# The prologue of a two-layer decoder trunk: another way to the first norm, and other PSUM banks for gates and one panel

## The diff under test

- The squares leave the loop over tiles: `add_squares`, `sum_pair` and ScalarE's two squares of a tile go. After the loop ScalarE squares `x_tok` itself, eight instructions of 128 x 1024 with `accum_out` to one column each. `first_norm` takes the root of these on SBUF.
- Gate sums go to `mps`; gate products follow their tile's transposes by three steps instead of two, and the gate weights are split after the low parts of tile 0 instead of before.
- Panel 1's weights get their high part from ScalarE after tile 5, the low part from GpSimd; it waits for no take. Panel 2 goes to `aps[:, 2:4]` and waits for none; panel 3 waits for panel 1's takes. The root's broadcast moves from the fourth weight tile of panel 1 to the first of panel 2.
- `gate_transposes` stands between the halves of panel 6 instead of 5, and `broadcast_rows` after panel 6; nothing stands between it and the mixing.
- The sixteen 4 x 128 subtractions become two of 4 x 1024 behind the loop of the maxima; takes move.
- Bias and lambda loads stand behind the second panel's load on SP; what VectorE does with them, and some constants, stand ahead of the root.

The diff, cut:

```diff
# SP
             load_x(1, NT)
-            ... gbias (two) and lam dma_starts
                 panel(0)
                 sp.wait_ge(gate_split, 1)
                 panel(1)
+                ... gbias (two) and lam dma_starts
# GpSimd
-            split(1, 1, 1, first=True, piece=PIECE)
+            low_part(1, 1, panel0_hi, 1)
# TensorE
 def half_panel(..., taken=None, weights=None, to=None):
+                to = dps[:, half] if to is None else to
-                pe.wait_ge(evac, 2 * g + half - 1 if taken is None else taken)
+                if taken != 0:
+                    pe.wait_ge(evac, 2 * g + half - 1 if taken is None else taken)
-            for s in range(NT + 2):
+            for s in range(NT + GATE_LAG):          # GATE_LAG = 3
...
-                        last = nc.tensor.matmul(dps[both, half], w_hi[:, 0, d, both], rh, ...)
+                        last = nc.tensor.matmul(mps[both, half], w_hi[:, 0, d, both], rh, ...)
-                    if s % 2 == 1:
-                        sum_pair((s - 3) // 2)
-            half_panel(G_MIX[0], G_MIX[0] % 2, 0, *one, hooks={3: lambda: broadcast_rstd(0)})
-            half_panel(G_MIX[0], G_MIX[0] % 2, 1, *one)
+            g = G_MIX[0]
+            for half in range(2):
+                half_panel(g, g % 2, half, *one, taken=0)
+            for half in range(2):
+                half_panel(g + 1, (g + 1) % 2, half, *one, taken=0, to=aps[:, 2 + half],
+                           hooks={0: lambda: broadcast_rstd(0)} if half == 0 else {})
+            for half in range(2):
+                half_panel(g + 2, g % 2, half, *one, taken=3 + half)
-            panels(G_MIX[0], G_MIX[0] % 2, 4, *one, skip=1)
-            half_panel(G_MIX[0] + 4, (G_MIX[0] + 4) % 2, 0, *one)
+            panels(G_MIX[0], G_MIX[0] % 2, 5, *one, skip=3)
+            half_panel(G_MIX[0] + 5, (G_MIX[0] + 5) % 2, 0, *one)
             gate_transposes()
-            half_panel(G_MIX[0] + 4, (G_MIX[0] + 4) % 2, 1, *one)
+            half_panel(G_MIX[0] + 5, (G_MIX[0] + 5) % 2, 1, *one)
             pe.wait_ge(gates_ready, 1)
             broadcast_rows(0)
-            panels(G_MIX[0], G_MIX[0] % 2, 6, *one, skip=5)
# ScalarE, in the loop over d
-                if d % 2 == 1 and d >= 3: ... (waits for the sums)
-                for half in range(2):
-                    last = nc.scalar.activation(squares_of(d)[:, half], h[:, d, cuts[half]], ACT.Square)
-                last.then_inc(sq_ready, 1)
+                if d == 5:
+                    act.wait_ge(w_ld[1], 16)
+                    nc.scalar.activation(w_hi[:, 1], w_raw[:, 1], ACT.Copy).then_inc(panel0_hi, 1)
+            for n in range(NB):
+                last = nc.scalar.activation(x_tok[:, n], x_tok[:, n], ACT.Square, accum_out=small[:, 4, n:n + 1])
+            last.then_inc(ss_done, 1)
# VectorE
-                if s >= 2 and s % 2 == 0:
-                    add_squares(s // 2 - 1)
-            norm(0)
+            ... lambda products, constants, bias scaled (from behind the root)
+            first_norm()
-            mlstm_takes(0, 0, 16)
+            mlstm_takes(0, 0, 32)
             dve.wait_ge(gate_act, 1)
             ... running sums, addition
-            mlstm_takes(0, 16, 24)
+            mlstm_takes(0, 32, 40)
             for c in range(NB):
                 ... maximum of the chunk, one-column subtraction
-                if c == 5:
+                if c == 3:
                     mlstm_takes(0, 40, 48)
-                ... two 4 x 128 subtractions, takes at c == 1, 4 and 7
+            ... the two subtractions, 4 x 1024 each
+            mlstm_takes(0, 48, 56)
             nc.vector.tensor_tensor(g_afloor, g_nb, g_m, ALU.subtract).then_inc(gate_dve, 1)
```

More of the change, by code:

```diff
@@ L554, in _ @@
             load_x(1, NT)
[L555 to L558, removed]
             m_w, a_w = m_w_in[0], a_w_in[0]
@@ L654, in first_inputs @@
                 panel(1)
+                for j in range(2):
+                    sp.dma_start(gbias[32 * j:32 * j + MH, 0:1],
+                                 m_b[0, MH * j:MH * (j + 1)].rearrange("(p t) -> p t", t=1)).then_inc(const_ld, 16)
+                sp.dma_start(lam[:, :, :], a_lam[0].partition_broadcast(P)).then_inc(const_ld, 16)
                 sp.wait_ge(xt_copied, 4)
@@ L1170, in _, with half_panel @@
         def _(pe):
-            def half_panel(g, slot, half, hi, lo, ready=None, base=0, hooks={}, order=range(NT), taken=None, weights=None):
+            def half_panel(g, slot, half, hi, lo, ready=None, base=0, hooks={}, order=range(NT), taken=None, weights=None,
+                           to=None):
+                to = dps[:, half] if to is None else to
                 wh, wl = (w_hi[:, slot], w_lo[:, slot]) if weights is None else weights
@@ L1182, in half_panel @@
                     rh, rl = piece(hi, k, half), piece(lo, k, half)
-                    nc.tensor.matmul(dps[:, half], wh[:, k], rh, start=(n == 0), stop=False)
-                    nc.tensor.matmul(dps[:, half], wl[:, k], rh, start=False, stop=False)
-                    last = nc.tensor.matmul(dps[:, half], wh[:, k], rl, start=False,
+                    nc.tensor.matmul(to, wh[:, k], rh, start=(n == 0), stop=False)
+                    nc.tensor.matmul(to, wl[:, k], rh, start=False, stop=False)
+                    last = nc.tensor.matmul(to, wh[:, k], rl, start=False,
                                             stop=(n == NT - 1))
@@ L1425, in other_panels @@
                     panels(g + 2 * i, g % 2, 2, *y)
[L1428 to L1435, removed]
             pe.wait_ge(const_ok, 4)
-            for s in range(NT + 2):
+            for s in range(NT + GATE_LAG):
                 if s < NT:
@@ L2443, in norm, with first_norm @@
                 rsqrt_of_twice(v, rstd[:, :], t).then_inc(rstd_ready, 1)
[L2444 to L2447, removed]
+            def first_norm():
+                dve.wait_ge(ss_done, 1)
+                v, t = small[:, 5], small[:, 6]
+                ch.link(nc.vector.tensor_scalar(v, small[:, 4], 0.5 / D, 0.5 * EPS, ALU.mult, ALU.add))
+                rsqrt_of_twice(v, rstd[:, :], t).then_inc(rstd_ready, 1)
+                dve.wait_ge(bc_done, 1)
+                nc.vector.tensor_copy(rstd_bc[:, 0], aps[:, 0])
+                ch.link(nc.vector.tensor_copy(rstd_bc[:, 1], aps[:, 1]))
             def norm_half(e, half, sums):
@@ L2825, in _ @@
                 if s == 1:
+                    dve.wait_ge(gain_ready, 1)
+                if s >= 1:
+                    for half in range(2):
+                        emit(0, s - 1, half, 2 * (s - 1) + half)
+                if s == 1:
                     used = slice(0, 32 + MH)
@@ L2830, in _ @@
                                             w_hi[:, 0, :, used].bitcast(f32), ALU.subtract).then_inc(gate_split, 1)
-                    dve.wait_ge(gain_ready, 1)
-                if s >= 1:
-                    for half in range(2):
-                        emit(0, s - 1, half, 2 * (s - 1) + half)
-                if s >= 2 and s % 2 == 0:
-                    add_squares(s // 2 - 1)
             for half in range(2):
@@ L2840, in _ @@
                 dve.wait_ge(half_done, half + 1)
[L2841 to L2842 removed]
+                ch.link(nc.vector.tensor_copy(z, mps[0:32 + MH, half]))
+                nc.vector.tensor_tensor(z, z, mps[64:96 + MH, half], ALU.add).then_inc(evac, 1)
             dve.wait_ge(evac, 2)
[L2844 removed]
+            dve.wait_ge(const_ld, 16 * 3)
+            pairs = flat(cb[:, :, :])[:, 0:P]
+            ch.link(nc.vector.tensor_tensor(pairs[:, 0:64], lam[:, 0], lam[:, 1], ALU.mult))
+            ch.link(nc.vector.tensor_tensor(pairs[:, 64:128], lam[:, 2], lam[:, 3], ALU.mult))
+            nc.vector.tensor_reduce(lamc[:, 2:4], pairs.rearrange("p (a b) -> p a b", a=2),
+                                    AX.X, ALU.add).then_inc(lam_sums, 1)
+            nc.vector.tensor_scalar(again[:, 0:1], gains[:, 6 * NT:6 * NT + 1], 1.0 - LAM_INIT, None, ALU.mult)
+            nc.vector.memset(rows_hl[:, :].bitcast(f32), 0.0)
+            nc.vector.tensor_tensor(selc[:, :], ident[:, 0:64], ident[:, 64:128], ALU.add)
+            nc.vector.memset(vt[:, :, MV:MV + 1], 1.0)
+            nc.vector.memset(mst[:, 0:1], 0.0)
+            nc.vector.tensor_scalar(gbias[0:4, 1:2], gbias[0:4, 0:1], 1.0 / CAP, None, ALU.mult)
+            nc.vector.tensor_scalar(gbias[32:36, 1:2], gbias[32:36, 0:1], 1.0 / CAP, None,
+                                    ALU.mult).then_inc(z_ready, 1)
+            first_norm()
             def mlstm_takes(hd, start, end):
@@ L2852, in mlstm_takes @@
                         dst, half = dsts[u // 16], (u // 8) % 2
-                        take(G_MIX[0] + u // 16, half, dst[:, half * HALF:(half + 1) * HALF])
+                        take(G_MIX[0] + u // 16, half, dst[:, half * HALF:(half + 1) * HALF],
+                             bank=aps[:, 2 + half] if u // 16 == 1 else None)
             def low_of_t(t, q):
```

64 lines of the change are left out of this document (19 added, 45 removed).

## The computation

```python
def rmsnorm(x, g):
    xf = x.astype(jnp.float32)
    y = xf * lax.rsqrt(jnp.mean(xf * xf, axis=-1, keepdims=True) + EPS)
    return (y * g.astype(jnp.float32)).astype(x.dtype)
...
u = rmsnorm(h, ln_mix[i])
q, k, v, o, ig, fg = jnp.split(u @ w_in, splits, axis=-1)   # 4 heads; ig, fg: 4 columns each
log_i = softcap(ig.astype(f32) + bg[:nh], GATE_SOFTCAP)
log_f = jax.nn.log_sigmoid(softcap(fg.astype(f32) + bg[nh:], GATE_SOFTCAP))
```

## Baseline

| | |
|---|---|
| runs | 2242.74, 2242.92, 2241.22 us; median 2242.74 |
| profiled execution | span 2241.5 us from the first to the last instruction; its time outside the profile is not given |
| TensorE busy | 2209.4 us, 99% |
| VectorE, ScalarE, GpSimd busy | 73%, 43%, 39% |
| first panel product | 38.35 us |
| first mixing product | 108.98 us |

### Its profile

One profiled execution on the slowest core, in us unless ns is written; L12 is line 12 of the kernel. 1 busy time (PEld: TensorE's weight loads), 2 busy tenths in 40 slices (PEclk: granted clock), 3 DMA queues, 4 the chain that ended last, 5 costly groups with the idle time before them and its releaser, 6 DMA issues.

```text
span 2241.5 us, 28700 instructions
## 1 busy us (share of the span) xinstructions
PE 2209.4 (99%) x10501; PEld 1836.1 (82%) x10501; DVE 1640.5 (73%) x2141; ACT 973.7 (43%) x1613; POOL 873.3 (39%) x805
## 2 busy tenths in 40 slices
PE   8999999999999999999999999999999999999998
PEld 6888887888888888888888888877888888888887
DVE  6867766499659479399577777786599569388397
ACT  6354444244343343345244455564354243343346
POOL 4845546200234233230766666675200234232320
PEclk9999999999999999999999999999999999999999
DMA  8677743363551632701522222222463542633601
GB/s 256 222 269 253 242 150 98 124 262 118 188 188 38 248 128 98 272 25 36 162 67 66 66 66 66 66 76 76 159 226 113 196 179 71 248 113 123 234 0 76
DMA packets 139844, 317.37 MB, mean 142 GB/s; under 512 B 8609, under 2 KB 82514, under 8 KB 126546
## 3 DMA queue, kind: packets, MB, share of 16 engines
q1 hardware_dynamic: 137552, 315.78, 41.1%
q10 hardware_dynamic: 2178, 0.06, 0.1%
HBM read 242.41 MB, written 56.62 MB: 133 GB/s over the span
## 4 chain that ended last, share of the span: by engine, by line
PE 92%; DVE 4%; ACT 2%; issue 1%; DMA 0%; POOL 0%; ACTq 0%; DVEq 0%; POOLq 0%
PE aps L1317 10%; PE aps L1321 10%; PE aps L1319 10%; PE mps L1317 4%; PE mps L1321 4%; PE dps L1317 4%; PE dps L1321 4%; PE mps L1319 4%; PE dps L1319 4%; PE dps L1183 3%; PE dps L1185 3%; PE dps L1184 3%; PE dps L1201 3%; PE dps L1203 3%; PE dps L1202 3%; PE mps L1677 2%
## 5 line engine op out<-in xcount | busy, mean ns | idle before, releaser
L1317 PE MATMUL aps<-b_ring,w_hi 128*128 128x512 f32 x640 | 249.3, 390 | 0.0
L1321 PE MATMUL aps<-b_ring,w_hi 128*128 128x512 f32 x640 | 249.0, 389 | 0.0
L1319 PE MATMUL aps<-b_ring,w_lo 128*128 128x512 f32 x640 | 249.0, 389 | 0.0
L1031 POOL TENSOR_TENSOR s_blk<-s_blk,a 128x1024 f32<-128x1024 f32 x24 | 68.6, 2859 | 379.4 <-DVE w_lo L2521 253.1
L2539 DVE TENSOR_TENSOR b_ring<-h,b_ring 128x1024 fp32r<-128x1024 f32 x120 | 206.3, 1726 | 5.6 <-ACT b_ring L1915 5.6
L909 POOL TENSOR_TENSOR w_hi<-w_raw,ones 128x256 fp32r<-128x256 f32 (+1 forms) x133 | 121.9, 946 | 201.7 <-PE dps L1203 103.8
L1023 POOL TENSOR_TENSOR s_blk<-a,a22u 128x1024 f32<-128x1024 f32 x12 | 34.9, 2907 | 327.0 <-DMA a<-in_w_up 320.0
L1317 PE MATMUL aps<-b_ring,a_hi 128*128 128x512 f32 x384 | 149.8, 390 | 0.0
L1321 PE MATMUL aps<-b_ring,a_hi 128*128 128x512 f32 x384 | 149.4, 389 | 0.0
L1319 PE MATMUL aps<-b_ring,a_lo 128*128 128x512 f32 x384 | 149.4, 389 | 0.0
L1317 PEld LDWEIGHTS aps<-b_ring,w_hi 128*128 128x128 f32 x640 | 120.1, 188 | 25.4 <-issue 0.7
(11 more groups left out here) (514 smaller groups left out, 6363.0 us busy)
## 6 DMA issues: line engine op xcount, KB each, us to landing
b_ring<-xs SPq DMA_DIRECT2D x42, 2048.0 KB, 7.9
xs<-b_ring SPq DMA_DIRECT2D x14, 2048.0 KB, 7.8
one_hi<-xm SPq DMA_DIRECT2D x19, 1024.0 KB, 5.0
one_lo<-xm SPq DMA_DIRECT2D x19, 1024.0 KB, 7.5
a<-in_w_up SPq DMA_DIRECT2D x16, 1024.0 KB, 5.4
a<-in_w_down SPq DMA_DIRECT2D x16, 1024.0 KB, 7.9
w_raw<-in_diff_w_in SPq DMA_DIRECT2D x24, 512.0 KB, 4.0
mix_a<-in_mlstm_w_in SPq DMA_DIRECT2D x36, 256.0 KB, 7.4
```

Of the source, the lines that this page charges most:

```text
L1317: nc.tensor.matmul(to[:, n], wh, ring[:, 0, k], start=new and k == 0, stop=False, skip_group_check=not new)
L1319: nc.tensor.matmul(to[:, n], wl, ring[:, 0, k], start=False, stop=False, skip_group_check=not new)
L1321: last = nc.tensor.matmul(to[:, n], wh, ring[:, 1, k], start=False, stop=(k == 3), skip_group_check=not new)
```

## Measured

New time over old: 1.0017, so close to no change.

| | before | after |
|---|---|---|
| median (13 runs each, same chip) | 2242.81 us (2241.17 to 2244.50) | 2246.98 us (2245.68 to 2248.56) |
| ratio | | 1.0017, 95% interval 1.0010 to 1.0024 |
| profiled execution, span | 2241.5 us | 2244.6 us (its time 2246.42) |
| first panel product | 38.35 us | 27.94 us |
| first mixing product | 108.98 us | 109.18 us |

The changed kernel is slower by 0.17%, 2.2 to 5.4 us by the interval: less than the 0.2% that the forecast called no change. TensorE starts its panels 10.4 us earlier and its mixing 0.2 us later. The page's first part for the kernel after, against the earlier trace rows, shows 64 matrix instructions and 6.6 us of TensorE work fewer; they bought nothing.

What follows compares the result with a forecast made beforehand. TensorE, busy 99% of the span, was taken to bound the kernel; 10 us saved before the first panel, less waits and clock losses, came to 2.0 us later, added to the median: 2244.7 us, range 2239.5 to 2248.5.

Steps and rivals of the forecast that it cites:

- forecast (a): Whole kernel: the cover that the panels gave is used up, the gain turns into waits; 2242 to 2247 us; 55%.
- clock loss at the first panel: Start of the first panel: TensorE's idling in 22 to 28 us lowers the clock once, 1.7 us (bounds 0 and 2.5).
- root hidden under the second panel: Roots done at 38.5 us, wanted after one weight tile of the second panel, near 40 to 42: no wait.
- wait for the fourth panel's weights: Before the fourth panel: GpSimd's split, behind the T2 combination, ends at 67.4 against 65.1: 2.3 us (bounds 0 and 4).
- take of the fifth panel's first half ends: VectorE does this take only after the whole gate chain; it ends at 89.0 us.
- sixth panel starts: TensorE wants the fifth panel's first take at 89.4 us and does not wait, with 0.4 us of cover.
- wait behind the gate transposes: Second half of the sixth panel: the fifth's second take comes behind the copies of the columns, 1.3 us.
- wait before the mixing: Between rows' broadcast and first mixing product: VectorE reads rows, makes low parts, takes a half panel; 5.5 us, not under 4.4.
- sum by then: At the mixing's start: 109.3 + 1.7 - 109.0, so 2.0 us later than the kernel before.
- behind 115 us: Rest of the kernel: the same TensorE-bound stream, no change; any change there would show the forecast wrong.
- gate chain: VectorE's gate sums (8.2 us with addition), running maxima, subtractions and takes, ahead of the fifth panel's first take.
- Rival (c): Sixth panel: running maxima held by GpSimd make the gate chain 5.8 us longer, 5.4 beyond cover: 2250 us; 15%.

Runs made afterwards that it cites:

- e1_rows_behind: Against the kernel after, VectorE reads the broadcast rows only after the take and low parts that the mixing waits for: 2239.73 us, ratio 0.9985.
- e3_take_early: Against the kernel after, both takes of the fifth panel stand before the copies of the gate columns: 2245.86 us, ratio 1.0011.
- e5_gates_back: Against the kernel after, gate transposes between the halves of panel 5 and the rows' broadcast before panel 6 again: 2237.87 us, ratio 0.9977.
- e2_split_first: Against the kernel after, GpSimd splits the fourth panel's weights before it combines T2: 2248.42 us, ratio 1.0022.
- e8_scale_early: On e5_gates_back: ScalarE scales all tiles before gate activations, GpSimd combines T2 before the split, a fourth-panel take moves into the maxima loop: 2236.14 us, ratio 0.9964.
- e7_rows_and_takes: On e1_rows_behind, both takes of the fifth panel also moved ahead of what made them late: 2239.03 us, ratio 0.9979.
- e9_second_in_dps: On e5_gates_back, the second panel goes to dps again and waits for the first's takes: 2245.77 us, ratio 1.0010.

## Review

### Why the forecast held, and where its steps were off

The forecast (a), that the cover is used up and the gain turns into waits, is what happened. Its steps:

| step | forecast | profile after |
|---|---|---|
| first panel product | 28.4 | 27.94 |
| clock loss at the first panel | 1.7 | none |
| root hidden under the second panel | cover 2 to 3 | done 39.73, broadcast 39.79: none left |
| wait for the fourth panel's weights | 2.3 | 2.50 |
| clock loss behind it | none | 1.7 |
| take of the fifth panel's first half ends | 89.0 | 87.41 |
| sixth panel starts | 89.4, no wait | 89.67, wait 0.67 |
| wait behind the gate transposes | 1.3 | 1.21 |
| wait before the mixing | 5.5 | 5.00 |
| mixing starts | 109.3 | 109.18 |
| clock loss behind it | 1.7 | 1.9 |
| sum by then | +2.0 | +2.09 |
| behind 115 us | nothing | +1.28 |

**What was right.** The loop, the three waits, their causes and the sum up to 119 us. The experiments show the causes: without the reading of the rows in between the 5.00 goes (`e1_rows_behind`), with the take early the 1.21 goes (`e3_take_early`), and with the gates' rows at their old place both go (`e5_gates_back`); the 2.50 goes when GpSimd does not wait for ScalarE before the split (`e2_split_first`, `e8_scale_early`). That the sum agrees to 0.1 us is in part luck: the second profile of the kernel before reaches the first chunk at 118.30, and against it the lag is 0.94.

**The clock.** One loss of 1.7 us was charged to the first panel; it came behind the fourth panel's wait. The sum is the same by luck of place. At the first panel it is a matter of the execution: there the clock of 20 to 30 us is 1.00 in the kernel after and 0.83 in `e7_rows_and_takes`, whose prologue has the same code, and it is below 1.00 in four of the eight changed kernels profiled:

```profile
20.00:30.00 10.00, 7.47 (x25) 3.98 (x23) 8.87 (x13) 9.19 (x17) 5.20 (x5) 0.83 0.98 363
```

Behind the 2.50 us wait the windows of 60 to 70 us show it in the kernel after (0.83), `e3_take_early` (0.83), `e5_gates_back` (0.83) and `e7_rows_and_takes` (0.86), but not in `e1_rows_behind`, which has the same wait:

```profile
60.00:70.00 10.00, 7.50 (x33) 5.89 (x32) 9.58 (x14) 2.04 (x3) 9.92 (x14) 1.00 0.83 257
```

The price behind the wait before the mixing varies too: 1.9 us in the kernel after, 2.7 behind an equal 5.00 in `e3_take_early` (108.65 to 119.53, against the 8.2 us of the kernel before). "Once" was therefore the wrong number: a loss should have been charged to each wait of some microseconds as likely, not as certain. What decides whether the clock falls is not shown here.

**Squares and root.** The eight squares take 8.4 us instead of 10.2, since the next begins before the read of the accumulator has ended (ScalarE of the kernel after):

```profile
25.61 1.05 ACT L2099 ACTIVATE x_tok<-x_tok 128x1024 f32<-128x1024 f32 x1
26.55 0.19 ACT L2099 ACTIVATION_READ_ACCUMULATOR x_tok<-x_tok 128x1 f32 x1
26.64 1.05 ACT L2099 ACTIVATE x_tok<-x_tok 128x1024 f32<-128x1024 f32 x1
```

The cover vanished all the same, behind the squares. The root began 1.0 us after they ended (35.05 against 34.03), because VectorE first did the lambda products and constants that the change had put there; the forecast had no term for these. One product of 128 x 64 took 2.46 us, where its like in the kernel before took 0.23 with GpSimd idle, and it ran beside one GpSimd instruction of 2.40. The rows are VectorE's and GpSimd's after, then VectorE's before:

```profile
30.80 2.46 DVE L2845 TENSOR_TENSOR cb<-lam 128x64 f32<-128x64 f32 x1
```

```profile
30.76 2.40 POOL L911 TENSOR_TENSOR w_lo<-w_raw,w_hi 128x1024 fp32r<-128x1024 f32 x1
```

```profile
47.73 0.23 DVE L2931 TENSOR_TENSOR cb<-lam 128x64 f32<-128x64 f32 x1
```

All eight changed kernels profiled have this product at 2.44 to 2.46 us: it lasted as long as the one long GpSimd instruction beside it. In the root itself the same 8-column product takes 0.17 us while GpSimd idles and 0.66 from the moment at which GpSimd combines (36.19 to 41.76), in eight instructions of 0.70 each.

```profile
35.67 0.17 DVE L2423 TENSOR_TENSOR small<-small,rstd 128x8 f32<-128x8 f32 x1
...
36.27 0.68 DVE L2423 TENSOR_TENSOR small<-small,rstd 128x8 f32<-128x8 f32 x1
```

The root ends 0.06 us before the broadcast starts, and TensorE waits 0.2 to 1.1 us for it in `e9_second_in_dps`, `e7_rows_and_takes`, `e3_take_early` and `e1_rows_behind`.

**The gate chain.** It came 1.6 us earlier than forecast, out of large errors of both signs: it began 2.1 earlier, and sums and addition took 3.9 instead of 8.2; against that a take held VectorE 1.05 for the third panel, the loop of the maxima with its take took 12.5 instead of 10.3, the two long subtractions with their floor 5.1 instead of 4.0 (each 1.7, the upper bound), and the last stretch 0.5 more.

```profile
70.79 1.73 DVE L2959 TENSOR_TENSOR nm<-mo,mst 4x1024 f32<-4x1024 f32 x1
72.53 1.66 DVE L2961 TENSOR_TENSOR nm<-mo 4x1024 f32<-4x1024 f32 x1
...
74.93 1.64 DVE L2964 TENSOR_TENSOR nm<-hn,mo 4x1024 f32<-4x1024 f32 x1
...
86.73 0.68 DVE L2469 SCALAR_TENSOR_TENSOR mo<-dps,rstd_bc 128x512 f32<-128x512 f32 x1
```

The durations of the earlier trace rows were carried over as if they were fixed; they differed with whether GpSimd worked beside them, and the change moved GpSimd's idle time from beside the maxima to beside the sums. Rival (c) did not decide here. What held the sixth panel for 0.67 us was its own weights, whose low parts GpSimd ended at 86.80 + 2.81 = 89.61: a wait that the forecast had not looked for, since it followed GpSimd only to the fourth panel.

**Behind 115 us.** "The rest of the kernel is the same stream" is the term that failed: 1.28 us at 1215.87, for a DMA that carries `q_lo`. Of its 16 transfers the slowest took 4.5 us to land before and 6.0 after. Every changed kernel profiled shows 1.8 to 2.1 us of this wait in all and a landing of 5.9 to 6.2, both profiles of the kernel before 0.6 and 4.5. Since no run undid the parts that all of them share (the moved loads of bias and lambda, the squares, the shortened loop), the cause is open. With it the sum is 3.4 us, inside the interval of 2.2 to 5.4. The profiled executions are 3.1 apart and the medians 4.2; the 13 runs of the kernel before lie up to 3.3 us apart, and nothing finer can be read from the medians.

### What to carry to other kernels

When a change starts the bounding engine earlier, follow each wait that its old idling covered; the gain is whatever the next late producer leaves, here a chain of gates on VectorE that stood ahead of the takes. Before a late step is moved later still, ask what is left between it and its reader: here a whole panel of 11 us was given away, and put back it turned a loss of 4 us into a gain of 5. Work moved into an idle stretch of GpSimd is not free when VectorE does small serial operations there: price it by the same operations' rows with GpSimd idle and busy.

### What was unexpected of the hardware

- Eight running sums of 4 x 128 took 2.61 to 2.62 us in the five kernels in which GpSimd was idle beside them (the kernel after, `e1_rows_behind`, `e3_take_early`, `e5_gates_back`, `e7_rows_and_takes`) and 6.21 to 6.67 in the four in which it worked (the kernel before in both profiles, `e2_split_first`, `e8_scale_early`, `e9_second_in_dps`); 8-column operations took 0.17 and 0.66, and a 128 x 64 product 0.23 and, beside one long GpSimd instruction, 2.46. The Trainium skill (SBUF — State Buffer, "Who interferes with whom") has the rule that fits; these are its prices for small operations.
- The granted clock in the prologue differs between executions of one kernel: 0.96 and 0.50 in 30 to 40 us of the kernel before.
- The slowest transfer of `q_lo`, in the second layer, lands 1.4 to 1.7 us later in a program whose first 110 us alone were changed.
